# A ninth weight slot for the experts, bias rows once per expert, and a reordered front and middle in a DeltaNet and expert layer

**Trace summary.** One profiled execution on the slowest core, in us unless ns is written; L12 is line 12 of the kernel. 1 busy time (PEld: TensorE's weight loads), 2 busy tenths in 40 slices (PEclk: granted clock), 3 DMA queues, 4 the chain that ended last, 5 costly groups with the idle time before them and its releaser, 6 DMA issues.

```text
span 2203.6 us, 45578 instructions
## 1 busy us (share of the span) xinstructions
PE 1826.6 (83%) x16061; PEld 1005.4 (46%) x16062; DVE 837.6 (38%) x2146; ACT 604.9 (27%) x1177; POOL 484.8 (22%) x749
## 2 busy tenths in 40 slices
PE   4689899989999877858889997989988798898880
PEld 2466767757677664432333342343333243333330
DVE  1446666666666653231222221222222122222226
ACT  3232222322223220212233322323322223233231
POOL 4342623525335140000111110111111011111113
PEclk8799999999999987868999998999999899999995
DMA  9312202022020015219997969889689959979985
GB/s 312 107 65 77 63 14 76 1 75 67 10 76 26 32 77 228 119 58 405 392 406 295 351 246 409 333 341 365 265 350 406 408 203 369 378 285 402 406 322 193
DMA packets 144026, 496.47 MB, mean 225 GB/s; under 512 B 13264, under 2 KB 56345, under 8 KB 111129
## 3 DMA queue, kind: packets, MB, share of 16 engines
q1 hardware_dynamic: 119346, 455.03, 53.5%
q0 software_dynamic: 8256, 27.40, 3.7%
q10 hardware_dynamic: 16391, 13.60, 1.9%
HBM read 481.43 MB, written 22.94 MB: 229 GB/s over the span
## 4 chain that ended last, share of the span: by engine, by line
PE 65%; DVE 12%; DMA 12%; issue 6%; ACT 2%; SPq 1%; POOL 1%; ACTq 0%; DVEq 0%; POOLq 0%
PE psum L1829 17%; PE psum L1853 13%; PE psum L1515 7%; DMA ring<-in_moe_w_gu 5%; DMA a_front<-xs,tok_now 5%; PE psum L1569 3%; PE psum L1745 2%; PE psum L1576 2%; PE psum L1525 2%; PE psum L1786 2%; PE psum L1802 2%; PE psum L1584 1%; DMA ys<-a_front 1%; PE psum L1669 1%; DVE ring L1016 1%
## 5 line engine op out<-in xcount | busy, mean ns | idle before, releaser
L1829 PE MATMUL psum<-ring,a_front 128*32 128x512 f32 x5056 | 588.7, 605 | 52.5 <-issue 25.6
L1853 PE MATMUL psum<-ring,a_front 128*32 128x256 f32 x5056 | 326.7, 418 | 11.6 <-POOL a_front L649 10.7
L1829 PEld LDWEIGHTS psum<-ring,a_front 128*32 128x32 f32 x5056 | 154.8, 111 | 381.0 <-issue 338.2
L1515 PE MATMUL psum<-a_front,ring 128*128 128x512 f32 (+1 forms) x640 | 266.4, 534 | 6.3 <-ACT ring L724 4.1
L1853 PEld LDWEIGHTS psum<-ring,a_front 128*32 128x32 f32 x5056 | 176.4, 120 | 147.3 <-issue 67.1
L630 POOL COPY tok_now<-tok_of 32x1 uint32 (+1 forms) x81 | 14.4, 178 | 811.0 <-PE psum L1786 647.1
L891 ACT ACT_TABLE_LOAD x79 | 101.4, 1283 | 275.8 <-PE psum L1829 275.8
L585 POOL TENSOR_TENSOR ring<-ring,lvl 128x384 f32<-128x384 f32 x96 | 108.2, 1127 | 309.8 <-DVE ring L1049 309.8
L1394 DVE TENSOR_TENSOR a_front<-a_front,psum 128x256 f32 x79 | 33.3, 421 | 349.5 <-PE psum L1858 343.1
L1380 DVE TENSOR_TENSOR a_front<-a_front,psum 128x512 f32<-128x512 f32 x79 | 54.3, 688 | 278.5 <-PE psum L1836 278.5
L1515 PEld LDWEIGHTS psum<-a_front,ring 128*128 128x128 f32 x640 | 114.1, 203 | 51.8 <-issue 36.1
(11 more groups left out here) (284 smaller groups left out, 2445.2 us busy)
## 6 DMA issues: line engine op xcount, KB each, us to landing
ring<-in_moe_w_gu SPq DMA_DIRECT2D x128, 2048.0 KB, 16.1
ring<-in_moe_w_down SPq DMA_DIRECT2D x64, 2048.0 KB, 22.9
ring<-in_ada_w SPq DMA_DIRECT2D x12, 2048.0 KB, 10.1
ring<-in_gdn_w_in SPq DMA_DIRECT2D x32, 512.0 KB, 4.2
ys<-a_front ACTq DMA_DIRECT2D x316, 32.0 KB
ys<-in_x POOLq DMA_DIRECT2D x1, 8192.0 KB, 32.4
ring<-in_gdn_w_out SPq DMA_DIRECT2D x1, 4096.0 KB, 14.0
x_sb<-in_x ACTq DMA_DIRECT2D x1, 2048.0 KB, 8.8
```

The source lines that it names most:

```text
L1515: ins = mm(b[:, 0:n_tok], win[:, q, k, :], hT[:, k, lo:lo + n_tok], start=(k == 0), stop=(k == KT - 1))
L1829: ins = mm(bank[q // 2][j * BLK:(j + 1) * BLK, :], xT[:, 2 * q + k, :], w[:, k, :, j * QC:(j + 1) * QC], start=(q % 2 == 0 and k == 0), st ...
L1853: ins = mm(bank[2 + q][j * BLK:(j + 1) * BLK, 0:QC], act_now[:, 4 * q + k, :], w[:, k, j * QC:(j + 1) * QC], start=(k == 0), stop=(q == 0 ...
```

**Old kernel.**

| what | us |
|---|---|
| median of 3 runs | 2203.2 |
| lowest and highest | 2200.77, 2207.69 |
| profiled execution, its own time | 2205.76 |
| span of its profile | 2203.6 |
| TensorE matmul busy | 1826.6 (83%) |
| VectorE, ScalarE, GpSimd busy | 837.6, 604.9, 484.8 |
| HBM traffic | 481.43 MB read, 22.94 MB written |

**Computes.**

```python
# x (1, 512, 1024), ctx (1, 256, 1024); six modulation rows from silu(c) @ ada_w + ada_b
hx = _modulate(_rmsnorm(x, norm_mix_g), sh1x, sc1x)      # the same for ctx
yc, yx = _gdn_mixer(hc, hx, ...)                         # 8 heads of 128; ends in  o @ w_out
x = x + g1x * yx
h = _modulate(_rmsnorm(x, norm_ffn_g), sh2x, sc2x)
logits = h @ router_w + router_b                         # 32 experts, top 4, softmax of the four
# tokens sorted by expert, padded to blocks of 32 rows of one expert
def expert_block(toks, e):
    gu = h_pad[toks] @ w_gu[e] + b_gu[e]                 # 1024 -> 2048
    x_glu = jnp.minimum(gu[:, :f], 7.0)
    x_lin = jnp.clip(gu[:, f:], -7.0, 7.0)
    act = x_glu * jax.nn.sigmoid(1.702 * x_glu) * (x_lin + 1.0)
    return act @ w_down[e] + b_down[e]                   # 1024 -> 1024
x = x + g2x * moe
return _rmsnorm(x, final_g)
```

**Change tried.**

- The buffer of the residual rows becomes a ninth slot of the weight ring. The rows are stored to memory after the second norm and loaded again when the last gate-up is done. The loops take three experts at a time instead of four, so that 18 chunks are two rounds of nine.
- The bias rows of gate-up and of down are made by matmuls once an expert, copied by ScalarE, and added by VectorE when it evacuates the first half of each result. VectorE does that evacuation in place of ScalarE.
- The activation is `silu(1.702 glu) * (lin + 1) / 1.702`, with the sum split into the glu half and the lin half.
- Front: all six chunks are normalised into six buffers; the gate matmuls come between the first projections.
- Middle: seven of eight heads of the output projection of chunks 0 and 1, and the first gate row, go between the last head's scan steps; the rest is interleaved with turning and logits; half of the modulation moves to VectorE, and the matmuls for positions and block ids are bf16.

```diff
-        slots = [ring[:, i * SLOT:(i + 1) * SLOT] for i in range(NSLOT)]
+        slots = [ring[:, i * SLOT:(i + 1) * SLOT] for i in range(NSLOT)] + [x_sb[:].rearrange("p c d -> p (c d)")]
+        ROUND = NSLOT + 1
...
-        xn = [carve(D), carve(D)]
+        xn = [carve(D), carve(D)] + [ring[:, 6 * SLOT + i * D:6 * SLOT + (i + 1) * D] for i in range(4)]
...
# SyncE
                 VT.wait(sp, 0, ("xn", i))
                 sp.dma_start(xs[i * P:(i + 1) * P, :], xn2[i % 2]).then_inc(s_store[i], 16)
+                sp.dma_start(xr[i * P:(i + 1) * P, :], x_sb[:, i]).then_inc(s_xaway, 16)
             PT_.wait(sp, 0, ("wo", NL - 1))
             for q in range(2):
                 load_chunk(6 + q, 1, q)
+            sp.wait_ge(s_xaway, 16 * NL)
+            load_chunk(8, 1, 2)
...
-                    load_chunk(m % NSLOT, 4 * i + (m + 8) // 6, (m + 8) % 6)
+                    load_chunk(m % ROUND, 3 * i + (m + ROUND) // 6, (m + ROUND) % 6)
...
+            sp.wait_ge(s_gu, total)
+            sp.dma_start(x_sb[:], xr.rearrange("(c p) d -> p c d", p=P)).then_inc(s_xback, 16)
...
# ScalarE, expert stage
+            act.wait_ge(s_bias_full, 1)
+            nc.scalar.activation(bias_gu_now, bank[6][:], ACT.Copy).then_inc(s_bias_now[0], 1)
             with act.Fori(0, E) as e:
                 nb, bs = plan_of(act, e)
+                act.wait_ge(s_yac, bs + 1)
+                nc.scalar.activation(bias_down_now, bank[7][:, 0:QC], ACT.Copy).then_inc(s_bias_now[1], 1)
                 with act.Fori(0, nb) as i:
                     b = bs + i
-                    act.wait_ge(s_ga, b + 1)
-                    act.wait_ge(DVb.sem, 5 * b + 1)
-                    nc.scalar.activation(gu_first, bank[0][:], ACT.Copy).then_inc(s_gac, 1)
                     act.wait_ge(s_ystore, 64 * bs + 1)
                     keep(b + e + 1, i)
                     DVb.wait(act, b, "glu")
-                    nc.scalar.activation(sig, glu, ACT.Sigmoid, scale=1.702).then_inc(s_sig, 1)
+                    nc.scalar.activation(sig, glu, ACT.Silu, scale=1.702).then_inc(s_sig, 1)
+                act.wait_ge(s_bias_full, e + 2)
+                act.wait_ge(s_gac, bs + nb + 1)
+                nc.scalar.activation(bias_gu_now, bank[6][:], ACT.Copy).then_inc(s_bias_now[0], 1)
                 keep(bs + nb + e + 1, nb)
...
# VectorE, gate-up of a block
+                    dve.wait_ge(s_ga, b + 1)
+                    V.tensor_tensor(gu_first, bank[0][:], bias_gu_now, ALU.add).then_inc(s_gac, 1)
                     dve.wait_ge(s_xt, b + 2)
                     scale_rows(0)
                     shift_rows(0, b + 1)
                     dve.wait_ge(s_gu, b + 1)
-                    DVb.done(V.tensor_tensor(gu_sum, gu_first, bank[1][:], ALU.add), "sum")
+                    DVb.done(V.tensor_tensor(glu, gu_first[:, 0:QC], bank[1][:, 0:QC], ALU.add), "sum")
                     DVb.done(V.tensor_scalar(glu, glu, 7.0, None, ALU.min), "glu")
-                    DVb.done(V.tensor_scalar(lin, lin, 7.0, -7.0, ALU.min, ALU.max), "lin")
+                    DVb.done(V.tensor_tensor(lin, gu_first[:, QC:2 * QC], bank[1][:, QC:2 * QC], ALU.add), "sum2")
+                    DVb.done(V.tensor_scalar(lin, lin, 7.0, -7.0, ALU.min, ALU.max), "clip")
+                    DVb.done(V.tensor_scalar(lin, lin, 1.0, 1.0 / 1.702, ALU.add, ALU.mult), "lin")
+                    dve.wait_ge(s_sig, b + 1)
+                    DVb.done(V.tensor_tensor(act_rows, lin, sig, ALU.mult), "act")
                     scale_rows(1)
-                    dve.wait_ge(s_sig, b + 1)
-                    DVb.done(V.tensor_tensor(sig, glu, sig, ALU.mult), "m")
                     shift_rows(1, b + 1)
-                    DVb.done(V.scalar_tensor_tensor(act_rows, lin, 1.0, sig, ALU.add, ALU.mult), "act")
...
# TensorE: bias rows of expert n, made between the last gate-up and the turn of the activation
+            def bias_rows_of(n):
+                pe.wait_ge(s_pick, n + 1)
+                pe.wait_ge(s_bias_now[0], n)
+                pe.wait_ge(s_bias_now[1], n)
+                for j in range(4):
+                    mm(bank[6][j * BLK:(j + 1) * BLK, :], pick_now[:], bias_gu[:, :, j * QC:(j + 1) * QC], start=True, stop=True)
+                for j in range(4):
+                    ins = mm(bank[7][j * BLK:(j + 1) * BLK, 0:QC], pick_now[:], bias[:, 2 * FF + j * QC:2 * FF + (j + 1) * QC],
+                             start=True, stop=True)
+                ins.then_inc(s_bias_full, 1)
...
# TensorE, front
-            advance(projection(0, "k", "kc", "v", "vc", "q"), 99)
+            advance(projection(0, "k"), 99)
+            # the matmuls of the gate columns
+            advance(projection(0, "kc", "v"), 99)
+            # the matmuls of the decay sums
+            advance(projection(0, "vc", "q"), 99)
...
# TensorE, middle
+            EARLY = (4, 5, 6, 0, 1, 2, 3)
+            def out_early(i):
+                for m, h in enumerate(EARLY):
+                    if m in (0, 3):
+                        pe.wait_ge(s_wout[m // 3], 16)
+                    for j in range(2):
+                        mm(turn_banks[i][j][:], oT[:, h, i * P:(i + 1) * P], wout[:, h, j * 512:(j + 1) * 512],
+                           start=(m == 0), stop=False)
+                        yield 0.86
+            def out_side():
+                yield from out_early(0)
+                yield from gate_row(0, 0)
+                yield from out_early(1)
+            side = out_side()
+            scan_steps(H - 1, side)
+            advance(side, 99)
             turned_out(H - 1, H, "kkA")
...
+            out_proj(2, 0, 1)
+            turn(0)
+            turn(1)
+            out_proj(3, 0)
+            logit_parts(0)
+            logit_parts(1)
+            out_proj(3, 1)
+            logits(0)
+            logits(1)
```

More of the change, by code:

```diff
@@ L156, in trunk @@
         decays = sb("decays", [P, 72, H])
+        logit_rows = [decays[:].rearrange("p c h -> p (c h)")[:, i * P:(i + 1) * P] for i in range(NL)]
+        counting = sb("counting", [P, 2, P], BF16)
+        group_sum = sb("group_sum", [P, 32])[:]
         convc = sb("convc", [P, 120])
@@ L353, in trunk @@
[L353 to L359, removed]
+        pe_tags = ["g1", ("wo", 0), ("wo", 1), ("wo", 2), ("tr", 0), ("tr", 1), ("lr", 0), ("lr", 1), ("wo", 3),
+                   ("lo", 0), ("lo", 1), ("tr", 2), ("lr", 2), ("lo", 2), ("tr", 3), ("lr", 3), ("lo", 3)]
@@ L365, in trunk @@
-        s_wout = sem("wout_loaded")
+        AT_ = Signal(sem("route_scalar"), [x for i in range(2) for x in (("ss", i), ("sq", i))]
+                     + [("h2T", 0), ("h2T", 1), ("ss", 2), ("sq", 2), ("ss", 3), ("sq", 3), ("h2T", 2), ("h2T", 3),
+                        "exp", "dg2", "g2b"])
+        G1 = Signal(sem("gate_row_made"), ["dg1", "g1b"])
+        s_wout = sems("wout_loaded", 3)
+        s_cnt = sem("counting_matrices_made")
         s_rw = sem("router_loaded")
@@ L701, in _ @@
                 ins.then_inc(fa_drained[i % 2], 1)
[L703 to L716, removed]
             SPANS = {"k": (pre_k, CTX + 6, SEQ), "kc": (pre_k, 2, CTX), "v": (pre_v, CTX + 6, SEQ), "vc": (pre_v, 2, CTX),
@@ L724, in evacuate @@
                 pb.release(nc.scalar.activation(dst[:, col:col + n_tok], b[:, 0:n_tok], ACT.Copy), tag)
+            act.wait_ge(s_small, 48)
+            mark(nc.scalar.activation(rates[:, 32:48], rates[:, 0:16], ACT.Exp))
+            act.wait_ge(s_fv, FV_U)
+            chain(nc.scalar.activation(ga[1], ga[0], ACT.Abs))
+            chain(nc.scalar.activation(ga[1], ga[1], ACT.Exp, scale=-1.0))
+            mark(nc.scalar.activation(ga[1], ga[1], ACT.Ln, bias=1.0))
+            evacuate(0, "k")
+            evacuate(0, "kc")
+            act.wait_ge(s_fps, 5)
+            for i in range(3):
+                mark(nc.scalar.activation(decays[:, 24 + 12 * i:36 + 12 * i, :],
+                                          bank[5][:, 96 * i:96 * i + 96].rearrange("p (q h) -> p q h", h=H),
+                                          ACT.Exp))
+            act.wait_ge(s_fv, FV_GB)
+            mark(nc.scalar.activation(decays[:, 12:24, :].rearrange("p (d c) h -> p d c h", d=2),
+                                      ga[3].rearrange("p c (d h) -> p d c h", d=2), ACT.Sigmoid))
             def decay(h, g):
@@ L843, in _ @@
             z_gate(H - 1)
+            nc.scalar.activation(counting[:, 0], tri[:, LT], ACT.Copy)
+            nc.scalar.activation(counting[:, 1], ones[:], ACT.Copy).then_inc(s_cnt, 1)
+            VT.wait(act, 0, "ada2")
+            for k in range(KT):
+                ins = nc.scalar.activation(diag[:, k, :], ident[:], ACT.Copy, scale=ada[:, 16 + k, 0:1])
+            G1.done(ins, "dg1")
+            PT_.wait(act, 0, "g1")
+            for j in range(2):
+                ins = nc.scalar.activation(g1b[:, j * 512:(j + 1) * 512], bank[j][:], ACT.Copy)
+            G1.done(ins, "g1b")
             squares_out(H - 1)
@@ L849, in h2t, with root2 @@
```

(185 more changed lines are left out.)

287 lines of the change are left out of this document (126 added, 161 removed).

**Forecast.** The prediction took the whole span as one chain of dependent stages, with matmuls the longer side in the experts. 2203 less 24 (front), 40 (middle) and 30 (experts) gave 2109 us, range 2068 to 2150.

**Outcome.**

| | before | changed |
|---|---|---|
| median, us | 2205.4 (4 runs) | 2106.0 (4 runs) |
| lowest and highest | 2200.8, 2209.5 | 2095.7, 2124.4 |
| profiled execution, its own time | 2205.8 | 2124.4 |
| span of its profile | 2203.6 | 2122.7 |

The account below looks back on a forecast made before the run.

Parts of the forecast that it names:

- 30 from the experts: Expert stage: shorter activation waits 13 us, fewer bias matmuls about 10 us, ninth weight slot 8 us; together about 30 us.
- Front, forecast 24: Before the first projections: normalising all six chunks while modulation weights arrive, gate arithmetic between projections; 24 of 46 us off.
- Middle, forecast 40: Output projection to logits: moved matmuls 12 us net, gate rows 6, shorter serial tail about 16, bf16 counting 6; together 40.
- the 16 that were forecast: Middle's serial tail of turn, modulate, logits: about 16 us shorter, since the first chunks finish under the projection.
- 4.6 of 6: Middle, planning before the first gate-up: bf16 counting was to save 6 us.
- where 18 were forecast: Middle, up to the projection's end: moved projection matmuls 12 us net, gate rows placed beside other work 6 us.
- the moved matmuls would stretch the last scan: Last scan: 28 of 64 projection matmuls, 24 us, move in and part stretches it, leaving 12 us net.
- Ninth slot, forecast 8: Expert weight ring: it can only take from 25.2 us of weight waits, and faster TensorE makes new ones; 8 us.
- Work on a block, forecast 23: Expert blocks: shorter activation waits 13 us; bias matmuls 33 times instead of 79, about 10 us, part lost to row gathers.
- the 13 that were forecast: Experts' activation wait: halving the first sum and folding the scale saves 0.4 us for each of 32 experts, 13 us.
- The strongest way to be slower: Experts: VectorE's evacuations hold TensorE 1.5 us in each of 79 blocks, ninth slot gives nothing; about 2215 us; slower 0.03.
- The matmuls are the longer side: Expert stage: matmuls were taken as the longer side, with each expert's last block leaving TensorE waiting for VectorE.

**Why the total was right and two of its terms were not.**

The forecast was 2109 us, made of 24 us from the front, 40 from the middle and 30 from the experts; 2106.0 was measured, and 2110.2 in a second set of runs. Two errors of about 10 us, one each way, cancelled, so that the total came out within 3 us was luck; that the front and middle carry most of the gain was not.

- **Main cause.** The new front and middle. With the kernel's old expert stage left as it was (eight slots, old work on a block), these two alone took the time from 2203.2 to 2129.6 us, 73.6 of the 93.1 us gained on that chip. The forecast had them at 64, and took it that time saved there comes off the end. It does: the expert stage behind it took 1174.8 us, against 1176.7 before.
- **Front, forecast 24.** The first projections end at 89.46 us in place of 116.18, 26.7 us less. Right, a little more than forecast.
- **Middle, forecast 40.** 48.2 us: the first gate-up starts 74.9 us earlier, less the front's 26.7. The serial tail of turning, modulating and logits went from 30.9 to 14.8 us, the 16 that were forecast; planning up to the first gate-up gave 4.6 of 6. The projection ended 27.6 us earlier beyond the front's share, where 18 were forecast. The step that failed there is that the moved matmuls would stretch the last scan. The scan got shorter instead, 22.1 us from its first to its fifth step in place of 26.7: with TensorE kept busy between scan steps its granted clock was 1.00 and not 0.52, and four matmuls of a step took 0.62 us in place of 1.21. (These figures are of the changed kernel's first profiled execution. In others with the same middle the first gate-up started 72 to 78 us earlier than before.)
- **Ninth slot, forecast 8.** Taking it out of the changed kernel cost 7.8 us; with the old work on a block it was worth 11.0. It took about 16 us of weight waits with the new work. Right by the medians, but single runs spread over 10 to 17 us, so the two differences say only that it is worth some 10 us. It is a small part of the gain.
- **Work on a block, forecast 23.** This is the term that was mis-sized: bias rows once per expert, evacuation by VectorE and the new activation were together worth 8.4 us with nine slots and 11.6 with eight. The savings were made, and larger than forecast: activation 8.9, down 23.9 and handover 4.9 us. TensorE's wait for the activation alone fell from 87.1 to 74.3 us, the 13 that were forecast. But gate-up, from an expert's first to its last matmul of that kind, grew by 18.4 us in the profiled executions. The forecast left out that moving the first evacuation from ScalarE to VectorE also moved a table load, 1.28 us. It now stood behind the wait for the stores of the expert before, and the rows' scaling had gone behind the activation as well. TensorE waited 15.2 us in all for the shift of the rows, in 12 blocks. A one-column copy that pulls the load ahead of that wait took these 15.2 us away and the median from 2110.2 to 2094.1 us (on another chip; all five runs lie below all eight of the changed kernel). It does not explain all of the growth: gate-up fell by only 5.8 us of the 18.4 with it, and the activation by a further 6.8. Of what is left, more waiting for weights and for fetched rows (42.7 us in place of 26.0) is the larger part; the forecast named both, but gave them no size.
- **The strongest way to be slower** that the forecast named, VectorE holding TensorE in each block, happened in small: 12 blocks of 79, by 1.3 us on average, and for a reason on ScalarE. The forecast's 2215 us for it does not come out of its own terms: 2109 us, plus 8 for a ninth slot that gives nothing, plus 79 times 1.5, is about 2236.
- **What bounds the stage.** "The matmuls are the longer side" was half of it. With half of the weight bytes left out the kernel took 2038.0 us, 72 us less, though TensorE's recorded waits for weights were only 22.5 us. Idle time at the turns fell by 20.5 us as well, with row fetches that landed in 2.9 us in place of 6.3, and the mean granted clock inside gate-up rose from 0.973 to 0.990; the shares of rows, stores and clock were not separated. Time saved on TensorE inside gate-up was in part lost again to the next row fetch: when the 15.2 us of waits for the shift went, waits for rows rose from 9.9 to 19.8.

Open: whether the first evacuation on VectorE is worth it at all once the load is ahead; the bias rows and the new activation were not run apart from it, and neither was the later scaling of the rows. Nor is it known why the changed kernel's single runs spread over 29 us in the first set and 14 in the second, where those of the kernel before spread over 9 and 17.

**What to carry to other kernels.**

When an operation leaves an engine, look at what it did besides its own work: here it stood ahead of a wait and had a table load with it, and when it left, 1.28 us went onto the way to the activation and the next rows. Independent matmuls put into the gaps of a scan of dependent steps can cost less than nothing: here the scan was 4.6 us shorter with them, at a granted clock of 1.00 in place of 0.52. That the clock is the reason is read from the two traces; the scan's own matmuls took half the time. And a wait list of one stream understates a loaded DMA side, 22.5 us where halving the stream gave 72: count the small fetches and stores that the big stream slows, not only the waits for the stream itself.

**What the runs showed of the hardware.**

- Four scan matmuls took 1.21 us where the granted clock was 0.52 and 0.62 us where it was 1.00. The scan's matmuls are the same in both kernels; what differs is whether TensorE had work between them.
- The same shows after the activation wait in the experts. An expert's first down block of 64 pass instructions takes 3.28 us from first to last start where the clock stays at 2.4 GHz, and mostly 4.4 to 5.4 us where 1.2 GHz was granted in part of it. With the old work on a block TensorE is idle for 2.63 us (median) ahead of the turn before such a block, 6 of the 32 blocks take 3.28 us, and they sum to 149.5 us. With the new work the idle time is 2.06 us, 16 of the 32 take 3.28 us, and the sum is 134.6: 15 of the 24 us that down lost.
- An indirect fetch of 32 rows of 4 KB landed in 6.3 us (median) beside the full weight stream and in 2.9 us beside half of it; the kernel's DMA share from 1101 to 1301 us was 0.83 and 0.57.
- A table load on ScalarE took 1.283 us in each of the 190 cases of the changed kernel's expert stage, and where its operand was ready the next activation instruction started about 0.01 us behind it.
